# A transformer block on eight cores: square sums on VectorE, Q by column halves, first query group in two halves

### What is the reference?

```python
def reference(x, norm_mix, w_in, w_pool, pool_scale, w_out, norm_ffn, w_query, sub_keys,
              expert_u, expert_v, norm_final):
    h = rmsnorm(x, norm_mix)                       # x: (1, 512, 1024), float32
    z = h @ w_in                                   # q | k | v for attention (8 heads x 64), p for pooling
    att = dilated_attention(q, k, v)               # three dilated windows
    pooled = pool_mixer(zp, w_pool, pool_scale)    # causal means over 2, 4, 8, 16
    x = x + concat(att, pooled) @ w_out
    hf = rmsnorm(x, norm_ffn)
    x = x + peer(hf, w_query, sub_keys, expert_u, expert_v)
    return rmsnorm(x, norm_final)

def peer(h, w_query, sub_keys, expert_u, expert_v):
    q = (h @ w_query).reshape(b, s, 8, 2, 128)
    sc = einsum('bshpc,hpkc->bshpk', q, sub_keys)
    top_s, top_i = top_k(sc, 16)                   # for each of the two halves p
    cand_s = top_s[..., 0, :, None] + top_s[..., 1, None, :]
    cand_i = top_i[..., 0, :, None] * 128 + top_i[..., 1, None, :]
    best_s, best_pos = top_k(cand_s, 16)           # 16 experts for each token and head
    gates = softmax(best_s)
    a = einsum('chkd,cd->chk', expert_u[idx], h)   # expert rows fetched from HBM
    return einsum('chk,chkd->cd', gelu(a) * gates, expert_v[idx])
```

### Which lines change?

The sum over the eight chunks of squares goes from eight ones-matmuls on PE, with a copy on ScalarE, to one reduction on VectorE. Q is computed as two column halves on the two halves of the partitions, so it needs two transposes where there were four folding matmuls. The identity and the folding matrix are made by GpSimd and are no longer part of the loaded constants. The first query group is computed in two halves of 128 columns, each copied out, transposed, scored and searched by itself.

```diff
@@ gpsimd
-            pool.memset(thirtieth[:], 1.0 / PREV).then_inc(set_done, 1)
+            pool.wait_ge(set_done, 1)
+            pool.affine_select(ident[:], ones[:], [[-1, P]], ALU.is_equal, 0.0, 0, 1).then_inc(ident_done, 1)
+            pool.wait_ge(ident_done, 1)
+            for h in range(2):
+                pool.tensor_tensor(fold[:, h * OWN:(h + 1) * OWN], ident[:, 0:OWN], ident[:, OWN:P], ALU.add).then_inc(fold_made, 1)
@@ scalar
-            act.wait_ge(sq4_done, 1)
-            act.wait_ge(x_own_done, 1)
-            act.activation(sq4[:], ps[:, SQ4_BANK, 0:FRAME], ACT.Copy).then_inc(sq4_out, 1)
+            act.wait_ge(ssq_done, 1)
+            act.activation(half_std, ps[:, SSQ_BANK, 0:FC], ACT.Sqrt, scale=0.25 / D, bias=eps_sb[:, 0:1]).then_inc(std_done, 1)
             piece_high(U_V, 0)
             piece_high(U_V, 1)
-            act.wait_ge(ssq_done, 1)
-            act.activation(half_std, ps[:, SSQ_BANK, 0:FC], ACT.Sqrt, scale=0.25 / D, bias=eps_sb[:, 0:1]).then_inc(std_done, 1)
-            piece_high(U_V, 2)
-            piece_high(U_V, 3)
+            act.wait_ge(x_own_done, 1)
             act.wait_ge(rbc_done, 1)
             act.activation(rbc[:], ps[:, RBC_BANK, 0:FRAME], ACT.Copy).then_inc(rbc_out, 1)
             act.wait_ge(w_used, U_Q + 2)
-            act.activation(q2[:], ps[:, Q_BANK], ACT.Copy).then_inc(q2_done, 1)
+            act.activation(q2[:], ps[:, Q_BANK, 0:W // 2], ACT.Copy).then_inc(q2_done, 1)
+            piece_high(U_V, 2)
+            piece_high(U_V, 3)
...
+            def first_query_out(p):
+                cols = slice(p * P, (p + 1) * P)
+                act.wait_ge(*((q_first_done, 1), freed(U_QUERY + 1))[p])
+                act.activation(q2p[:, 0, cols], ps[:, QP_BANK + p, 0:P], ACT.Copy).then_inc(q2p_done, 1)
+
+            def first_query_folded_out(p):
+                act.wait_ge(qf_done, p + 1)
+                act.activation(qpT[:, 0, p], ps[:, QPT_BANK + p, 0:P], ACT.Copy).then_inc(qpT_done, 1)
@@ tensor
-            pe.wait_ge(sq_done, KD)
-            for k in range(KD):
-                g = k % 4
-                last = pe.matmul(ps[g * PREV:(g + 1) * PREV, SQ4_BANK, 0:FRAME], ones[:, 0:PREV], sq[:, k],
-                                 start=k < 4, stop=k >= 4)
-            last.then_inc(sq4_done, 1)
             def square_sums():
-                pe.wait_ge(set_done, 3)
-                pe.wait_ge(sq4_out, 1)
+                pe.wait_ge(sq_sum_done, 1)
                 for c in range(FC):
-                    last = pe.matmul(ps[:, SSQ_BANK, c:c + 1], sq4[:, c * P:(c + 1) * P], thirtieth[:, 0:1], start=True, stop=True)
+                    last = pe.matmul(ps[:, SSQ_BANK, c:c + 1], sq_sum[:, c * P:(c + 1) * P], ones[:, 0:1], start=True, stop=True)
...
-                last = side_by_side(Q_BANK, x_own[:, k], u, k % KU, k < KU, k >= KU)
+                for c in range(2):
+                    last = pe.matmul(ps[c * OWN:(c + 1) * OWN, Q_BANK, 0:W // 2], x_own[:, k],
+                                     unit(u)[:, k % KU, c * (W // 2):(c + 1) * (W // 2)], start=k == 0, stop=k == KD - 1)
...
-            for i in range(PAIRS):
-                last = pe.matmul(ps[:, QT_BANK, i * OWN:(i + 1) * OWN], q2[:, i * P:(i + 1) * P], fold[:, 0:OWN],
-                                 start=True, stop=True)
+            for j in range(2):
+                last = pe.transpose(ps[:, QT_BANK, j * P:(j + 1) * P], q2[:, j * P:(j + 1) * P], ident[:])
...
+            def first_part(p, k, first, done):
+                u = U_QUERY + k // KU
+                for h in range(2):
+                    c = h * (W // 2) + p * P
+                    last = pe.matmul(ps[h * OWN:(h + 1) * OWN, QP_BANK + p, 0:P], hT[:, k],
+                                     unit(u)[:, k % KU, c:c + P], start=first, stop=done)
+                return last
+
+            def first_transpose(p):
+                pe.wait_ge(q2p_done, p + 1)
+                pe.transpose(ps[:, QPT_BANK + p, 0:P], q2p[:, 0, p * P:(p + 1) * P], ident[:]).then_inc(qf_done, 1)
+
+            def first_scores(p):
+                pe.wait_ge(qpT_done, p + 1)
+                if p == 0:
+                    pe.wait_ge(keys_in, 16)
+                for half in range(2):
+                    last = pe.matmul(ps[half * OWN:(half + 1) * OWN, HT_BANK + p, 0:N_KEYS],
+                                     qpT[:, 0, p, half * OWN:(half + 1) * OWN], skT[:, half * 2 + p], start=True, stop=True)
+                last.then_inc(sc_done, 1)
+
             def first_queries():
...
-                query_part(0, 2, False, False)
-                query_part(0, 3, False, False).then_inc(w_used, 1)
-                query_part(0, 6, False, False)
-                query_part(0, 7, False, True).then_inc(w_used, 1)
+                for k in (2, 3, 6):
+                    first_part(0, k, False, False)
+                first_part(0, 7, False, True).then_inc(q_first_done, 1)
+                for k in (0, 1, 2):
+                    first_part(1, k, k == 0, False)
+                first_transpose(0)
+                first_part(1, 3, False, False).then_inc(w_used, 1)
+                for k in (4, 5):
+                    first_part(1, k, False, False)
+                first_scores(0)
+                first_part(1, 6, False, False)
+                last = first_part(1, 7, False, True)
+                last.then_inc(w_used, 1)
+                first_transpose(1)
+                first_scores(1)
@@ vector
+            dve.wait_ge(sq_done, KD)
+            dve.tensor_reduce(sq_sum[:], sq[:].rearrange("p k t -> p t k"), AX.X, ALU.add).then_inc(sq_sum_done, 1)
+
-            piece_low(U_V, 0)
-            piece_low(U_V, 1)
             dve.wait_ge(std_done, 1)
             root(half_std, var, std, rcol, ps[:, SSQ_BANK, 0:FC]).then_inc(rcol_done, 1)
-            piece_low(U_V, 2)
-            piece_low(U_V, 3)
+            for k4 in range(KU):
+                piece_low(U_V, k4)
...
             def early_picks():
-                dve.wait_ge(sc_done, 1)
-                scores = [ps[:, SC_BANK[0], p * N_KEYS:(p + 1) * N_KEYS] for p in range(2)]
                 for p in range(2):
-                    last = dve.max(topv[:, p, few], scores[p])
-                then(last)
-                for p in range(2):
-                    last = dve.max_index(topi[:, p, few], topv[:, p, few], scores[p])
+                    dve.wait_ge(sc_done, p + 1)
+                    then(dve.max(topv[:, p, few], scores(0, p)))
+                    last = dve.max_index(topi[:, p, few], topv[:, p, few], scores(0, p))
                 then(last)
```

More of the change, by code:

```diff
@@ L66 @@
 PIECES = 8
-PREV = 32
-FOLD_AT, IOTA_AT, SCALE_AT, GAIN_AT = P, 2 * P, 2 * P + TOPK, 2 * P + TOPK + 4
+IOTA_AT, SCALE_AT, GAIN_AT = 0, TOPK, TOPK + 4
 CONSTS = GAIN_AT + KD + 4
@@ L102, in block_program @@
         cst, o = at("cst", [P, CONSTS], F32, o)
-        ident, fold, iota = cst[:, 0:P], cst[:, FOLD_AT:FOLD_AT + P], cst[:, IOTA_AT:IOTA_AT + TOPK]
+        ident, o = at("ident", [P, P], F32, o)
+        fold, o = at("fold", [P, P], F32, o)
+        sq_sum, o = at("sq_sum", [P, FRAME], F32, o)
+        iota = cst[:, IOTA_AT:IOTA_AT + TOPK]
         pool_scale, gain_col = cst[:, SCALE_AT:SCALE_AT + 4], cst[:, GAIN_AT:GAIN_AT + KD]
@@ L120, in block_program @@
         stat, o = at("stat", [P, 2, 8], F32, o)
-        thirtieth, o = at("thirtieth", [P, 8], F32, o)
         xg, o = at("xg", [P, KD, REACH], F32, o)
@@ L178, in block_program @@
         rbc, o = at("rbc", [P, FRAME], F32, R)
-        q2, o = at("q2", [P, W], F32, o)
+        q2, o = at("q2", [P, W // 2], F32, o)
         q_diag, o = at("q_diag", [P, PAIRS, P], F32, o)
@@ L185, in block_program @@
         mixT, o = at("mixT", [P, KD, OWN], F32, o)
-        sq4, o = at("sq4", [P, FRAME], F32, o)
         assert o <= R + 4 * KD * LINE
@@ L192, in block_program @@
         ps = ctx.enter_context(nc.psum_tensor("ps", [P, 8, W], F32))
-        SSQ_BANK, RBC_BANK, Q_BANK, QT_BANK, SQ4_BANK = 6, 7, 4, 5, 7
+        SSQ_BANK, RBC_BANK, Q_BANK, QT_BANK = 6, 7, 4, 5
         V_BANK = (6, 7, 4)
@@ L203, in block_program @@
         QP_BANK, QPT_BANK = 4, 6
-        SC_BANK = (2, 3, 7, 1)
+        SC_BANK = (None, 7, 3, 1)
         x0_in = sem("x0_in")
@@ L229, in block_program @@
         sq_done = sem("sq_done")
-        sq4_done = sem("sq4_done")
-        sq4_out = sem("sq4_out")
+        sq_sum_done = sem("sq_sum_done")
+        ident_done = sem("ident_done")
+        fold_made = sem("fold_made")
+        q_first_done = sem("q_first_done")
         ssq_done = sem("ssq_done")
@@ L505, in query_out @@
                 if n >= 2:
-                    act.wait_ge(qf_done, n - 1)
+                    act.wait_ge(qf_done, n)
                 act.activation(q2p[:, n % 2], ps[:, QP_BANK + n % 2, 0:W // 2], ACT.Copy).then_inc(q2p_done, 1)
             def query_folded_out(n):
-                act.wait_ge(qf_done, n + 1)
+                act.wait_ge(qf_done, n + 2)
```

(68 more changed lines are left out.)

### What did one profiled run look like?

How to read it: one execution, slowest core, us unless ns; L and a number is a source line. 1 busy time by engine, 2 the same in 40 slices (tenths; PEclk the granted TensorE clock), 3 DMA queues, 4 the chain that set the end, 5 groups by cost and what they waited for, 6 DMA issues and landing times.

```text
span 289.8 us, 2618 instructions; the slowest of 8 cores (286.0 to 289.8 us)
## 1 busy us (share of the span) xinstructions
PE 193.8 (67%) x897; PEld 92.0 (32%) x897; DVE 173.4 (60%) x460; ACT 56.1 (19%) x119; POOL 93.6 (32%) x86
## 2 busy tenths in 40 slices
PE   8799899999880833576066452545576555699973
PEld 8795678875440510111011110111110111133221
DVE  2790998113595039888998469865454454453742
ACT  3441806410210172002200022000000000000032
POOL 0030593000176102178128422173234250382000
PEclk9999999999996685599669855595557555779998
DMA  6999999999899999999999999999999999999971
GB/s 162 320 323 354 325 348 335 349 334 349 296 276 308 335 337 342 345 327 337 339 344 339 343 342 339 334 332 346 326 352 331 338 339 326 352 329 335 309 261 38
DMA packets 14557, 92.69 MB, mean 320 GB/s; under 512 B 1616, under 2 KB 2128, under 8 KB 4432
## 3 DMA queue, kind: packets, MB, share of 16 engines
q0 software_dynamic: 9792, 67.11, 68.7%
q1 hardware_dynamic: 4608, 25.28, 26.2%
q10 hardware_dynamic: 144, 0.13, 0.1%
HBM read 92.26 MB, written 0.26 MB: 319 GB/s over the span
## 4 chain that ended last, share of the span: by engine, by line
DMA 43%; PE 25%; DVE 15%; another core or an unknown queue 4%; issue 4%; ACT 4%; POOL 3%; SPq 2%; POOLq 0%; DVEq 0%
DMA rows<-experts,idx 28%; DMA w_raw<-w_units 8%; DMA rows<-experts,half_idx 7%; DVE rows L1006 5%; PE ps L811 5%; PE ps L727 4%; POOL rows L431 3%; PE ps L689 3%; PE ps L621 2%; DVE diag L1021 2%; PE ps L622 2%; PE ps L623 2%; PE ps L662 1%; ACT a_gelu L539 1%
## 5 line engine op out<-in xcount | busy, mean ns | idle before, releaser
L811 PE MATMUL ps<-rows,diag 128*64 128x512 f32 x256 | 88.2, 821 | 76.2 <-DVE diag L1021 74.1
L423 POOL DMA_INDIRECT rows<-experts,idx x60 | 66.4, 1106 | 127.3 <-PE ps L811 85.9
L1006 DVE CUSTOM_DVE_ANT_0 rows<-rows,hf 128x1024 f32<-128x1024 f32 x64 | 77.2, 1222 | 42.5 <-DMA rows<-experts,idx 42.4
L811 PEld LDWEIGHTS ps<-rows,diag 128*64 128x64 f32 x256 | 19.7, 175 | 143.2 <-DVE diag L1021 110.0
L539 ACT ACTIVATE a_gelu<-a_dot,stat 128x2 f32<-128x2 f32 (+1 forms) x34 | 10.0, 295 | 137.9 <-DVE a_dot L1006 137.9
L1021 DVE TENSOR_SCALAR diag<-cst,a_gelu,gates 128x64 f32<-128x64 f32 x64 | 17.8, 349 | 13.6 <-ACT a_gelu L539 11.8
L802 PE MATMUL ps<-x,cst 128*128 128x512 f32 x32 | 17.2, 666 | 0.0
L431 POOL DMA_INDIRECT rows<-experts,half_idx x8 | 10.2, 1271 | 13.1 <-PE ps L811 11.2
L853 DVE TENSOR_TENSOR w_lo<-w_raw,w_hi 128x512 fp32r<-128x512 f32 x8 | 7.9, 1040 | 6.7 <-ACT w_hi L453 6.7
L621 PE MATMUL ps<-w_hi,x_hi 128*128 128x512 f32 x24 | 9.9, 414 | 0.0
L802 PEld LDWEIGHTS ps<-x,cst 128*128 128x128 f32 x32 | 5.9, 206 | 11.1 <-issue 11.1
(11 more groups left out here) (164 smaller groups left out, 250.7 us busy)
## 6 DMA issues: line engine op xcount, KB each, us to landing
w_raw<-w_units SPq DMA_DIRECT2D x14, 1024.0 KB, 21.4
w_more<-w_units SPq DMA_DIRECT2D x4, 1024.0 KB, 18.0
kx<-keys_x SPq DMA_DIRECT2D x3, 904.0 KB, 11.3
skT<-sub_keysT SPq DMA_DIRECT2D x1, 1024.0 KB, 21.1
rows<-experts,idx POOLq DMA_INDIRECT x60, 25.6
kx<-keys_x SPq DMA_DIRECT2D x1, 452.0 KB, 6.2
att_sb<-att_consts SPq DMA_DIRECT2D x1, 320.0 KB, 24.4
kx<-keys_x SPq DMA_DIRECT2D x1, 256.0 KB, 3.2
```

The costliest lines, as they stand in the source:

```text
L423: pool.indirect_dma_start(rows[:, j % BUFS], None, experts, bass.IndirectOffsetOnAxis(ap=idx[:, j // TOPK, j % TOPK:j % TOPK + 1], axis=0) ...
L811: last = pe.matmul(ps[c * OWN:(c + 1) * OWN, 0], diag[:, g % DIAGS, i], rows[:, j % BUFS, D + c * W:D + (c + 1) * W], start=False, stop=j ...
L1006: dve.tensor_tensor_reduce(u, u, hf[:], 1.0, 0.0, ALU.mult, ALU.add, a_dot[:, j:j + 1]).then_inc(dots_done, 1)
```

### What were the times without the change?

| | before |
|---|---|
| time, median of 3 runs | 295.59 us |
| the profiled execution: its span, slowest core | 289.8 us |
| spans of the 8 cores | 286.0 to 289.8 us |
| mean granted TensorE clock of that core | 0.795 |
| PE, VectorE, ScalarE, GpSimd busy | 67%, 60%, 19%, 32% |
| moved by DMA | 92.69 MB, 320 GB/s over the span |
| of it, expert rows (the software queue) | 67.11 MB |

### Faster or slower?

The kernel now needs 2.1% more time.

The changed kernel takes 301.92 us (median of 4 runs, 300.35 to 302.11) against 295.12 us (294.46 to 295.89) for the kernel before: ratio 1.0207, 95% interval 1.0164 to 1.0250. It was forecast at 294.3 us, so it went the other way by about 6 us.

A forecast was written before the change was run, and what follows sets the result against it. The prediction took the kernel to be bound by its DMA transfers. An earlier first gather (1.0 us) and constants no longer loaded (0.3) made 1.3 us off 295.59, or 294.3 us, range 292.7 to 296.2.

The forecast's parts named there:

- The kernel is bound by its transfers, and they run dry only once, ahead of the first gather: From 88 to 200 us the DMA share is 0.99; only from 77 to 80 us do queues run dry, losing 1.1 us.
- The reduction takes 3.2 us: In the front, VectorE's sum over 3,072 elements takes 3.2 us at 1.04 ns each, ready near 25.5 us.
- the forecast gain ahead of the first gather: Between last weights and first expert rows: the first gather, at 77.03 us before, comes about 1.0 us sooner.
- The scores wait behind four low pieces, and 1.2 us is kept: Scores, at 36.49 us before, wait on VectorE's scaled keys and Q behind four low pieces; 1.2 us of gain stays.
- The values can start 1.8 us sooner: In the front, the values' first matmul, waiting until 31.22 us for the scales, can start about 1.8 us sooner.
- From then on PE runs almost without a gap: From the scores on, PE was said to run almost without a gap, behind the 1.2 us kept there.
- The split first query group gives back 0.2 us: Ahead of the first gather, splitting the first query's matmuls in two costs about 0.2 us; only the first half's search is hidden.
- The constants are worth 0.3 us: In the loads, 0.13 MB of constants no longer moved are 0.4 us at 337 GB/s, of which 0.3 is counted.
- The rival named, 296.9 us by a slow reduction and dear split queries,: Reduction takes twice 3.2 us, split query costs 1.5 us, first gather 1.3 us later: 296.9 us; chance of slower 0.11.

### Why was the prediction wrong?

**The main cause.** The change was forecast to bring the first gather of expert rows forward by 1.0 us; it came 7.75 us later (84.78 against 77.03 us, slowest cores), the transfer queues stood idle for 7.0 instead of 1.1 us, and the time rose by 2.07%. The main cause is a reordering on ScalarE that the diff holds beside the things its title names: the third and fourth high pieces of the first value weights are made behind the copies of the scales and of Q instead of ahead of them. VectorE's two low pieces and the attention mask, which stand ahead of the scaled keys, then run just when GpSimd multiplies 1,136 columns of x with the scales and sums them for the pooling, and they are held up: two pieces 3.77 instead of 1.26 us, the mask 1.27 instead of 0.36 us. From the scales to the scaled keys it takes 6.20 us instead of 0.82. PE is idle for 4.65 us ahead of the scores, and the clock granted behind that is 0.58 on average over four us, mostly the lower level of 1.2 GHz, which makes the scores 4.54 instead of 2.74 us. With only ScalarE's order of the pieces put back the ratio to the kernel before was 1.0067 (1.0031 to 1.0104); with that and GpSimd made to wait for the mask it was 0.9959 (0.9918 to 1.0001), everything else of the change in place. With the changed order kept and only GpSimd's multiplication held back behind the scaled keys it was 1.0110 (1.0047 to 1.0172), so the overlap of the two engines alone is about half of the loss; in that run the scales and the scaled keys were 2.8 us apart. The change also moved VectorE's first two low pieces behind the root of the square sums; no run put that back, and without the added wait the mask still lost its place to GpSimd on one core of the run with ScalarE's order put back.

**"The kernel is bound by its transfers, and they run dry only once, ahead of the first gather": right in the main.** The queues' added idle time is 5.9 us between the slowest cores and 3.0 to 6.5 us core by core, the loss by the ratio 6.1 us. But 1.7 of the 5.9 us are a second hole at 56 to 62 us, where weights wait for buffers that the values free late.

**"The reduction takes 3.2 us": too small by 2.3 us.** It took 5.50 us, 1.79 ns an element, as it reads with a stride of 1,536 bytes; 1.04 ns an element came from reductions that read in order. With the addends side by side it took 3.34 us. The Trainium skill, SBUF — State Buffer, section "Door 1: The DMA port swizzle (why `[64,N]` ≈ `[32,N]`)", notes that SBUF is read in lines of 16 bytes and that each access that crosses to a new line is penalised; the two durations agree in direction. But this term did not decide the outcome: with the stride in place, the order mended and the mask made to go first the kernel was not slower than before, and with the reduction taken away but the changed order kept the first gather still came at 82.6 to 84.0 us on cores 0 to 5. It did bear on the forecast gain ahead of the first gather: with the order mended and the mask first, that gather came on average at 77.22 us on cores 0 to 5 with the stride and at 75.76 us without it, against 76.76 us before the change.

**"The scores wait behind four low pieces, and 1.2 us is kept": the step that failed.** It took the pieces and the mask at their old durations and in their old place in time. The four pieces do stand ahead of the scaled keys in both kernels, but the last two now begin at 34.76 us instead of 30.73 us, beside GpSimd. The scores started 6.07 us later instead of 1.2 us sooner. The price could be read before the change: four low pieces of the next weights, beside GpSimd's sums, took 5.38 us there and not 2.5.

**"The values can start 1.8 us sooner": the second step that failed.** They came 1.9 us later on the slowest core (33.10 against 31.22 us), behind scales that were 1.94 us late there and 1.07 us on average. On that core PE had been idle for 1.82 us waiting for the reduction, and the 16 matmuls of Q behind it took 3.62 us (granted clock 0.66 from 28 to 33 us) where the 16 ahead of it took 1.95.

**"From then on PE runs almost without a gap": wrong at its start.** The gap of 4.65 us lies right ahead of the scores, and its price includes 1.80 us of slower matmuls.

**"The split first query group gives back 0.2 us": near, but not shown by itself.** From the end of the scores to the first gather it is 37.68 us against 37.80 us, a gain of 0.12 us for the whole stretch; on two of the eight cores it is 37.92 us. The forecast's gain of 1.0 us for the first gather doesn't follow from its own steps either: 1.2 kept and 0.2 given back make 1.4.

**"The constants are worth 0.3 us": not seen.** 0.13 MB less is moved (92.56 against 92.69 MB); no run took this part alone.

**The rival named, 296.9 us by a slow reduction and dear split queries,** had the direction and neither the cause nor the size.

**How the two engines hold each other up.** In the runs the mask took 2.58 us where it began 0.45 us behind GpSimd's multiplication and 0.35 us where it began ahead of it; the low pieces took 1.26 us for two with GpSimd still, while the scaled keys, which read one operand from PSUM, took 1.94 us beside GpSimd and without it. The Trainium skill, SBUF — State Buffer, section "Who interferes with whom", says that a VectorE instruction with two SBUF inputs (against a GpSimd instruction that reads SBUF), or one such as tensor_scalar in a mode that uses two ports, contends with GpSimd for a shared pair of ports, that whoever issues first holds it for the whole instruction, and that one with at most one SBUF input outside those modes goes free. The traces agree: where the mask took 2.58 us it ended 0.2 us behind the end of GpSimd's instruction (34.91 against 34.69 us).

### What carries over to other kernels?

When a diff moves work of one engine in time, look which other engine is on SBUF at the new time: durations from the old rows hold only for the old neighbours. An order that comes from a race, here a mask and a multiplication begun 0.03 us apart in the old kernel, is worth one explicit wait where losing it costs 2.2 us: with the wait the ratio was 0.9959 where it had been 1.0067. And read the small reorderings of a diff, not only the parts that its title names.

### What did the runs show of the hardware?

A VectorE tensor_scalar of 384 columns took 0.35 us ahead of a GpSimd tensor_tensor of 1,136 columns and 2.58 us when begun 0.45 us behind its start.

A reduction over eight addends took 5.50 us with a stride of 1,536 bytes and 3.34 us in order; writing 384 squares on ScalarE took 0.51 us in order and 0.94 us with a stride of 32 bytes.

PE idle for about 2 us ended differently on equal cores of one run, the one with ScalarE's order and the square sums put back. The scores took 4.17 to 4.54 us on five cores and 2.85 us on three. On core 2 the clock fell to 0.57 in the window behind an idle time of 1.98 us, and the scores took 4.54 us:

```profile
38.00:42.00 4.00, 4.00 (x7) 2.14 (x8) 4.00 (x3) 0.00 (x0) 3.70 (x4) 0.57 0.99 317
```

On core 5 it stayed at 1.00 behind 1.97 us, and the scores took 2.85 us:

```profile
38.00:42.00 4.00, 4.00 (x16) 2.83 (x15) 4.00 (x4) 0.00 (x0) 3.78 (x3) 1.00 1.00 326
```
